# Token factors of a normalisation: seven one-column matmuls replaced by a diagonal read on the vector engine

## The chip, the cores and the metric

The kernel runs on the 8 cores of one Trainium2 chip. The cores exchange nothing: each computes 128 of the 1024 tokens of the output and recomputes what it needs of earlier tokens (704 columns). The metric is the device time in microseconds (us) of the slowest core, as a median over runs.

Of the engines of a core, TensorE (PE; PEld is its loading of weights) multiplies, VectorE (DVE), ScalarE (ACT) and GpSimd (POOL) work element by element, and SyncE (SP) issues the loads of weights from HBM.

## What is computed

One layer in float32 with D_MODEL 1024: a feed-forward block, a mixer of two branches (a causal convolution and a dilated attention in three head groups), a second feed-forward block and a last normalisation. The part that matters here is the normalisation ahead of the mixer:

```python
def rmsnorm(x, g):
    xf = x.astype(jnp.float32)
    y = xf * lax.rsqrt(jnp.mean(xf * xf, axis=-1, keepdims=True) + EPS)
    return (y * g.astype(jnp.float32)).astype(x.dtype)

x = x + 0.5 * swiglu_ffn(rmsnorm(x, ffn1_norm[l]), ffn1_w_gate[l], ffn1_w_up[l], ffn1_w_down[l])
h = rmsnorm(x, mix_norm[l])
proj = h @ w_in[l]
u_conv, q, k, v, g_conv, g_attn = jnp.split(proj, split_at, axis=-1)
...
mixed = jax.nn.sigmoid(g_conv) * y_conv + jax.nn.sigmoid(g_attn) * y_attn
x = x + mixed @ w_o[l]
x = x + 0.5 * swiglu_ffn(rmsnorm(x, ffn2_norm[l]), ffn2_w_gate[l], ffn2_w_up[l], ffn2_w_down[l])
return rmsnorm(x, final_norm)
```

The factor of a token, 1/sqrt(mean + EPS), is applied only behind the projection, to its result.

## The kernel before

The activations lie with features on partitions and the 704 tokens of a core along the free axis. Every product with a weight is made of three matmuls: weight and activation are split into a rounded part (`w_hi`, `h_hi`) and a rest (`w_lo`, `h_lo`). The weights come in slabs of 128x1024. For each slab, ACT writes `w_hi` from `raw` (line 1145, first instruction), DVE the rest `w_lo` (line 1463), and both rings hold five slabs. So ACT may write slab s only when PE has opened slab s - 5 + 1, and `at_slab(s)` on ACT and DVE means that all slabs up to s + 4 are done first. Each engine runs its instructions in the order in which they are written; semaphores tie the engines together.

Behind the first feed-forward block, the mixer begins in this order on PE: two value slabs of head group 2, then the statistics, then eight transposes of the own tokens (line 770), the third value slab, the U stage (16 slabs, eight rounds `i` of a gate slab and a value slab for the convolution, results of 128x288), the fourth value slab, the Q stage (12 slabs for the queries), and the K stage (12 slabs for the keys).

The factors exist in two forms. In the row form, `rstd` (it lies in `scores_odd`), all 128 partitions hold the same 704 values: two matmuls of `mean_ones` with `acc`, the sum of squares that POOL has made (line 636), give the mean on each partition. ACT takes the root (line 1247), DVE the reciprocal (line 1679). DVE multiplies the results that have tokens along the free axis (U, keys) by this form. In the token form, `tok_rstd` (128x7), a column holds the factors of a block of 128 tokens, one on each partition. ACT uses a column of it as its per-partition scale where tokens lie on partitions: `keep_values` (line 1259), `keep_queries` (line 1279), and half of it for the output gates (line 1344). Before, it comes from PE too: for each of seven blocks a matmul with `acc` as the loaded weight and one column of `mean_ones` as the moving side (line 765; the trace shows each matmul in float32 as two), then root and reciprocal on 7 columns (lines 1249 and 1680).

In a round of the U stage DVE splits a slab, scales the gate result (`u_gate`), splits a second slab, scales the value result (`u_val`, both line 1719), and in rounds 2 to 5 makes ten steps of the depthwise convolution (`conv_steps`, line 1705). ACT takes the sigmoid of `u_gate`, POOL multiplies both to `z`. PE may write the results of round i only when `u_scaled` says that round i - 2 has been read.

Of the kernel before, what the change touches and what calls it, by code (L numbers as in the profile page):

```python
# [53 lines left out]
KEYS = sum(hi - lo for lo, hi in SPAN)  # L54
KEY_AT = (0, 384, 768, KEYS)

TOKEN_BLOCKS = (0, P, 2 * P, 3 * P, NEAR, NEAR + P, NEAR + 2 * P)
FIRST_BLOCK = (4, 1, 0)
OWN_BLOCK = 3

# [156 lines left out]
def build_block(nc, first_in, x_in, w_slabs, taps_in, consts, slopes_in, dists, final_gain, out):  # L217
    with ExitStack() as ctx:
# [137 lines left out]
        def quarter(b):  # L356
# [60 lines left out]
            sem("wo_ready"), sem("x2_made"), sem("x2_turned"), sem("h2_rounded"), sem("h2_ready"))  # L417
        row_squared, row_summed, row_rooted, row_inverted = (
            sem("row_squared"), sem("row_summed"), sem("row_rooted"), sem("row_inverted"))
        root_table = sem("root_table")  # L420
        gate2_ready, gate2_act, up2_ready, f2_made = (
            sem("gate2_ready"), sem("gate2_act"), sem("up2_ready"), sem("f2_made"))
        f2_turned, f2_rounded, f2_ready = sem("f2_turned"), sem("f2_rounded"), sem("f2_ready")
# [131 lines left out]
        @block.gpsimd  # L555
        def _(pool):
            p = nc.gpsimd

            for i in range(KT):
                pool.wait_ge(squared, KT + i + 1)  # L560
                if i == 0:

                    pool.wait_ge(mean_ready, 1)
                    pool.wait_ge(w_made, FT - PLAIN)
                    p.tensor_copy(acc[:, :], squares2[:, i % 2]).then_inc(square_added, 1)
                else:
                    pool.wait_ge(square_added, i)
                    p.tensor_tensor(acc[:, :], acc[:, :], squares2[:, i % 2], ALU.add).then_inc(square_added, 1)


            pool.wait_ge(prep_ready, 2 * KT)
            pool.wait_ge(rstd_ready, 3)
            own = slice(OWN, OWN + P)
            p.tensor_copy(own_hi[:, :, :], h_hi[:, :, own].bitcast(F32)).then_inc(own_made, 1)
            p.tensor_copy(own_lo[:, :, :], h_lo[:, :, own].bitcast(F32)).then_inc(own_made, 1)


            for i in range(KT):
                pool.wait_ge(u_gated, i + 1)
                pool.wait_ge(u_scaled, 2 * i + 2)  # L580
                p.tensor_tensor(z[:, i].rearrange("p s j -> p (s j)"), u_val[:, i % 2], u_gate[:, i % 2],
                                ALU.mult).then_inc(z_made, 1)


            pool.wait_ge(o_ready, SLOTS)
            pool.wait_ge(gates_ready, 4)
            pool.dma_start(gain_row[:, :], final_gain.to_broadcast([P, D_MODEL])).then_inc(gain_loaded, 16)
# [3 lines left out]
        def _(pe):  # L591
# [168 lines left out]


            pe.wait_ge(down_added, N_DOWN1)
            statistics(1, lambda h: bank(4 + h)[:, 0:PART])
            for b, t in enumerate(TOKEN_BLOCKS):
                end = pe.matmul(bank(4)[:, PART + b:PART + b + 1], acc[:, t:t + P], mean_ones[:, 0:1],
                                start=True, stop=True)
            end.then_inc(mean_ready, 1)

            for d in range(KT):
                end = pe.transpose(bank(6 + d // 4)[:, cols(d % 4)], x_t[:, d, OWN:OWN + P], ident)  # L770
# [4 lines left out]
            for i in range(KT):  # L775
                for w in range(2):
                    s, b = S_U + 2 * i + w, U_BANK[i % 2][w]
                    if i == 0:

                        pe.wait_ge(prep_ready, 2 * KT)  # L780
                        pe.wait_ge(rooted, 4)
                    elif i == 1:
                        pe.wait_ge(x_own_made, 2)
                    else:
                        pe.wait_ge(u_scaled, 2 * (i - 2) + w + 1)
                    pe.wait_ge(slab_split, s + 1)
                    for k in range(KT):
                        first, end = products(two(bank(b)[:, 0:2 * CONV_EACH]), weights(s, cols(k)),
                                              (conv_columns(h_hi[:, k]), conv_columns(h_lo[:, k])), k == 0, k == KT - 1)
                        if k == 0:  # L790
                            opened(s, first)
                    end.then_inc(u_ready, 1)
# [307 lines left out]
        def _(act):  # L1100
# [145 lines left out]
            for h in range(2):  # L1246
                a.activation(rstd[:, h * PART:(h + 1) * PART], bank(4 + h)[:, 0:PART], ACT.Sqrt,
                             bias=eps[:, :]).then_inc(rooted, 1)
            a.activation(tok_rstd[:, :], bank(4)[:, PART:PART + len(TOKEN_BLOCKS)], ACT.Sqrt,
                         bias=eps[:, :]).then_inc(rooted, 1)  # L1250
            act.wait_ge(x_turned, 1)
            for h in range(2):
                a.activation(x_own[:, h * 512:(h + 1) * 512], bank(6 + h), ACT.Copy).then_inc(x_own_made, 1)
# [11 lines left out]
                act.wait_ge(u_scaled, 2 * i + 1)  # L1265
                a.activation(u_gate[:, i % 2], u_gate[:, i % 2], ACT.Sigmoid).then_inc(u_gated, 1)
            at_slab(S_V[2][3])
            act.wait_ge(rstd_ready, 3)
            keep_values(2, 0)

            def keep_queries(g):
# [171 lines left out]
        def _(dve):  # L1443
# [23 lines left out]
            def at_slab(s):  # L1467
                split_until(s + N_W)
# [206 lines left out]
                        split_until((j + 1) // 2 + 1)  # L1675

            at_slab(S_V[2][1])
            dve.wait_ge(rooted, 4)
            v.reciprocal(rstd[:, :], rstd[:, :]).then_inc(rstd_ready, 1)
            v.reciprocal(tok_rstd[:, :], tok_rstd[:, :]).then_inc(rstd_ready, 1)  # L1680
            dve.wait_ge(rstd_ready, 3)
            v.tensor_scalar(half_rstd[:, :], tok_rstd[:, OWN_BLOCK:OWN_BLOCK + 1], 0.5, None, ALU.mult).then_inc(half_made, 1)

            conv_done = [0]

# [25 lines left out]
            for i in range(KT):  # L1711
                at_slab(S_U + 2 * i)
                for w, dst in enumerate((u_gate, u_val)):
# [3 lines left out]
                    if i >= 2:  # L1717
                        dve.wait_ge(z_made, i - 1)
                    v.tensor_tensor(two(dst[:, i % 2]), two(bank(U_BANK[i % 2][w])[:, 0:2 * CONV_EACH]),
                                    conv_columns(rstd[:, :]), ALU.mult).then_inc(u_scaled, 1)  # L1720
                if 2 <= i < 6:

                    conv_steps(10)
            at_slab(S_V[2][3])
            conv_steps(10)

# [377 lines left out]
```

## Time and profile before

| what | value |
|---|---|
| median of 3 runs | 847.17 us (847.16 to 862.38) |
| profiled execution, time of the slowest core | 846.68 us |
| its span, from the first instruction to the last (core 7) | 844.7 us |
| spans of the eight cores | 841.3 to 844.7 us |
| mean granted clock of TensorE, by core | 0.996 to 1.000 |
| busy: PE, PEld, DVE, ACT, POOL | 834.6, 788.5, 673.0, 395.7, 27.3 us |

The span is that of the core which sets the time; some 2 us lie around it. A busy share is an average over all stages, and PE's busy time counts pipelined matmuls, whose ends overlap. Whether an engine has time left in a stage is read from its idle gaps there, and what a wait is worth from the engine that ends last.

### The profile page before, as it was taken

To read this page: it belongs to the slowest core of one execution; us is meant where nothing else is said; L and a number is where in the kernel's file an instruction comes from. 1 tells how busy PE (TensorE), PEld (TensorE's weight loads), DVE (VectorE), ACT (ScalarE), POOL (GpSimd) and SP (SyncE) were. 2 spreads that over 40 slices of the span, in tenths; PEclk is the share of its full clock that TensorE was granted. 3 is DMA by queue.
4 is the path that set the end of the run, shared out by engine and by line. 5 is a ranking of instruction groups with operands and counts; after the bars stand their busy time and mean duration, and the time that the engine had idled before them with its cause. 6 is when DMAs were issued, how large, how long until landed. Compare 5 with 4: busy or idle time off the path is not lost.

```text
span 844.7 us, 12426 instructions; the slowest of 8 cores (841.3 to 844.7 us)
## 1 busy us (share of the span) xinstructions
PE 834.6 (99%) x4942; PEld 788.5 (93%) x4942; DVE 673.0 (80%) x988; ACT 395.7 (47%) x492; POOL 27.3 (3%) x23
## 2 busy tenths in 40 slices
PE   8999999999999999999999999999999999999997
PEld 7999999999999999999999989988997888988886
DVE  4889987756677677775776976967999997999997
ACT  5534343413323324431443344465224579788885
POOL 0000000000000000000000431100000000000000
PEclk9999999999999999999999999999999999999999
DMA  8320231411322322151115124458332399999992
GB/s 243 109 99 1 100 88 63 150 50 50 100 64 87 100 63 88 50 151 50 50 54 196 51 100 181 151 201 253 114 130 100 122 310 312 300 344 342 345 331 87
DMA packets 21225, 122.07 MB, mean 145 GB/s; under 512 B 2480, under 2 KB 2864, under 8 KB 9392
## 3 DMA queue, kind: packets, MB, share of 16 engines
q1 hardware_dynamic: 20016, 118.57, 41.9%
q10 hardware_dynamic: 1008, 2.19, 0.8%
q8 instruction: 40, 0.66, 0.3%
q0 software_dynamic: 144, 0.52, 0.3%
q14 instruction: 17, 0.14, 0.1%
HBM read 120.74 MB, written 0.52 MB: 144 GB/s over the span
## 4 chain that ended last, share of the span: by engine, by line
PE 91%; DVE 4%; ACT 2%; DMA 1%; issue 1%; SPq 0%; DVEq 0%; ACTq 0%
PE ps L594 11%; PE ps L596 11%; PE ps L595 11%; PE ps L682 10%; PE ps L685 9%; PE ps L686 9%; PE ps L628 9%; PE ps L624 8%; PE ps L626 8%; DVE w_lo L1463 2%; DMA raw<-w_slabs 1%; PE ps L875 1%; PE ps L900 1%; ACT w_hi L1145 1%; PE ps L890 0%
## 5 line engine op out<-in xcount | busy, mean ns | idle before, releaser
L1131 ACT ACTIVATE w_hi<-raw 128x1024 fp32r<-128x1024 f32 (+2 forms) x112 | 101.1, 908 | 158.9 <-PE ps L682 62.7
L1454 DVE TENSOR_TENSOR w_lo<-raw,w_hi 128x1024 fp32r<-128x1024 f32 (+2 forms) x112 | 115.7, 1039 | 45.4 <-ACT w_hi L1131 44.7
L1145 ACT ACTIVATE w_hi<-raw 128x1024 fp32r<-128x1024 f32 x88 | 92.2, 1057 | 81.6 <-PE ps L594 77.5
L1463 DVE TENSOR_TENSOR w_lo<-raw,w_hi 128x1024 fp32r<-128x1024 f32 x88 | 107.7, 1237 | 19.8 <-ACT w_hi L1145 19.0
L624 PE MATMUL ps<-f_hi,w_hi 128*128 128x352 f32 x352 | 112.2, 321 | 0.0
L626 PE MATMUL ps<-f_lo,w_hi 128*128 128x352 f32 x352 | 112.1, 321 | 0.0
L682 PE MATMUL ps<-h_hi,w_hi 128*128 128x352 f32 x288 | 92.7, 322 | 0.0
L685 PE MATMUL ps<-h_lo,w_hi 128*128 128x352 f32 x288 | 92.6, 322 | 0.0
L686 PE MATMUL ps<-h_hi,w_lo 128*128 128x352 f32 x288 | 92.5, 321 | 0.0
L628 PE MATMUL ps<-f_hi,w_lo 128*128 128x352 f32 x352 | 85.0, 323 | 0.0
L594 PE MATMUL ps<-h_hi,w_hi 128*128 128x288 f32 (+2 forms) x224 | 71.7, 320 | 0.0
L596 PE MATMUL ps<-h_hi,w_lo 128*128 128x288 f32 (+2 forms) x224 | 71.5, 319 | 0.0
L595 PE MATMUL ps<-h_lo,w_hi 128*128 128x288 f32 (+2 forms) x224 | 71.5, 319 | 0.0
L682 PE MATMUL ps<-t_hi,w_hi 128*128 128x352 f32 x216 | 69.7, 323 | 0.0
L686 PE MATMUL ps<-t_hi,w_lo 128*128 128x352 f32 x216 | 69.3, 321 | 0.0
L685 PE MATMUL ps<-t_lo,w_hi 128*128 128x352 f32 x216 | 69.2, 320 | 0.0
L594 PE MATMUL ps<-w_hi,h_hi 128*128 128x512 f32 (+1 forms) x176 | 68.6, 390 | 0.0
L596 PE MATMUL ps<-w_hi,h_lo 128*128 128x512 f32 (+1 forms) x176 | 67.0, 381 | 0.0
L1705 DVE SCALAR_TENSOR_TENSOR y<-z,taps,y 128x128 f32<-128x128 f32 x240 | 67.0, 350 | 0.0
L595 PE MATMUL ps<-w_lo,h_hi 128*128 128x512 f32 (+1 forms) x176 | 66.9, 380 | 0.0
L624 PEld LDWEIGHTS ps<-f_hi,w_hi 128*128 128x128 f32 x352 | 66.1, 188 | 0.6 <-DVE f_lo L1557 0.3
L626 PEld LDWEIGHTS ps<-f_lo,w_hi 128*128 128x128 f32 x352 | 66.1, 188 | 0.0
(224 smaller groups left out, 1771.5 us busy)
## 6 DMA issues: line engine op xcount, KB each, us to landing
raw<-w_slabs SPq DMA_DIRECT2D x59, 1024.0 KB, 5.5
raw<-w_slabs SPq DMA_DIRECT2D x18, 768.0 KB, 6.5
key_raw<-w_slabs SPq DMA_DIRECT2D x12, 1024.0 KB, 21.1
late_raw<-w_slabs SPq DMA_DIRECT2D x10, 1024.0 KB, 19.7
last_raw<-w_slabs SPq DMA_DIRECT2D x6, 1024.0 KB, 26.3
raw<-w_slabs SPq DMA_DIRECT2D x20, 256.0 KB, 5.1
later_raw<-w_slabs SPq DMA_DIRECT2D x3, 1024.0 KB, 22.2
value_raw<-w_slabs SPq DMA_DIRECT2D x2, 1024.0 KB, 14.6
```

The lines of the kernel that those rows point to most:

```text
L594: first = pe.matmul(dst, left[0], right[0], start=start, stop=False)
L595: pe.matmul(dst, left[0], right[1], start=False, stop=False)
L596: return first, pe.matmul(dst, left[1], right[0], start=False, stop=stop)
L624: at = pe.matmul(dst[h], hi, m_hi[:, part[h]], start=start, stop=False)
L626: pe.matmul(dst[h], hi, m_lo[:, part[h]], start=False, stop=False)
L628: end = pe.matmul(dst[h], lo, m_hi[:, part[h]], start=False, stop=stop)
L682: at = pe.matmul(dst, hi, m_hi[:, k], start=start and k == 0, stop=False)
L685: pe.matmul(dst, hi, m_lo[:, k], start=False, stop=False)
L686: end = pe.matmul(dst, lo, m_hi[:, k], start=False, stop=stop and k == 3)
L1131: a.activation(ringed(w_hi, first, n, wide), staged(d, at, n, wide), ACT.Copy).then_inc(granule_rounded, n)
L1454: v.tensor_tensor(ringed(w_lo, first, n, wide), staged(d, at, n, wide), ringed(w_hi, first, n, wide).bitcast(F32), ALU.subtract).then_inc( ...
L1463: v.tensor_tensor(ring_slab(w_lo, s), raw_slab(s), ring_slab(w_hi, s).bitcast(F32), ALU.subtract).then_inc(slab_split, 1)
```

## The change

The seven one-column matmuls go, and with them ACT's root and DVE's reciprocal of their result. DVE makes the token form from the row form instead: for a block it multiplies the 128x128 piece of `rstd` by the identity matrix `ident` and lets the instruction sum along the free axis into a column of `tok_rstd` (`accum_out`); what is left on partition p is the factor of token p of the block. The product itself goes into `ln_rstd`, which is not in use yet. One such instruction stands behind `u_val` in each of rounds 2 to 6, two in round 7, and `half_rstd` follows them.

```diff
-TOKEN_BLOCKS = (0, P, 2 * P, 3 * P, NEAR, NEAR + P, NEAR + 2 * P)
+TOKEN_BLOCKS = tuple(slice(_t, _t + P) for _t in (0, P, 2 * P, 3 * P, NEAR, NEAR + P, NEAR + 2 * P))
+TOKEN_FROM = (0, 0, 0, 1, 2, 3, 4, 5, 7)
...
-            pool.wait_ge(rstd_ready, 3)
+            pool.wait_ge(rstd_ready, 2)
...
-            statistics(1, lambda h: bank(4 + h)[:, 0:PART])
-            for b, t in enumerate(TOKEN_BLOCKS):
-                end = pe.matmul(bank(4)[:, PART + b:PART + b + 1], acc[:, t:t + P], mean_ones[:, 0:1],
-                                start=True, stop=True)
-            end.then_inc(mean_ready, 1)
+            statistics(1, lambda h: bank(4 + h)[:, 0:PART]).then_inc(mean_ready, 1)
...
-                        pe.wait_ge(rooted, 4)
+                        pe.wait_ge(rooted, 3)
...
-            a.activation(tok_rstd[:, :], bank(4)[:, PART:PART + len(TOKEN_BLOCKS)], ACT.Sqrt,
-                         bias=eps[:, :]).then_inc(rooted, 1)
...
-            act.wait_ge(rstd_ready, 3)
+            act.wait_ge(token_made, len(TOKEN_BLOCKS))
             keep_values(2, 0)
...
-            dve.wait_ge(rooted, 4)
+            dve.wait_ge(rooted, 3)
             v.reciprocal(rstd[:, :], rstd[:, :]).then_inc(rstd_ready, 1)
-            v.reciprocal(tok_rstd[:, :], tok_rstd[:, :]).then_inc(rstd_ready, 1)
-            dve.wait_ge(rstd_ready, 3)
-            v.tensor_scalar(half_rstd[:, :], tok_rstd[:, OWN_BLOCK:OWN_BLOCK + 1], 0.5, None, ALU.mult).then_inc(half_made, 1)
+            dve.wait_ge(rstd_ready, 2)
+            dve.wait_ge(const_loaded, 16)
+
+            def token_factor(b):
+
+                if b:
+                    dve.wait_ge(token_made, b)
+                v.scalar_tensor_tensor(ln_rstd[:, :], rstd[:, TOKEN_BLOCKS[b]], 1.0, ident, ALU.mult, ALU.mult,
+                                       accum_out=tok_rstd[:, b:b + 1]).then_inc(token_made, 1)
...
+                for b in range(TOKEN_FROM[i], TOKEN_FROM[i + 1]):
+                    token_factor(b)
                 if 2 <= i < 6:
 
                     conv_steps(10)
+            dve.wait_ge(token_made, len(TOKEN_BLOCKS))
+            v.tensor_scalar(half_rstd[:, :], tok_rstd[:, OWN_BLOCK:OWN_BLOCK + 1], 0.5, None, ALU.mult).then_inc(half_made, 1)
```

On PE, at the statistics, the kernel before has this order (the waits of an instruction stand in brackets):

```order
L636 MATMUL ps<-acc,const 128x352 [waits square_added,const_loaded,down_added]
L636 MATMUL ps<-acc,const 128x352
L765 MATMUL ps<-const,acc 128x1 x7
L770 MATMUL ps<-const,x_and_norms 128x128 x8
L594 MATMUL ps<-w_hi,h_hi 128x512 [waits prep_ready,slab_split]
```

In the changed kernel, whose line numbers differ by a few, the same place on PE reads:

```order
L637 MATMUL ps<-acc,const 128x352 [waits square_added,const_loaded,down_added]
L637 MATMUL ps<-acc,const 128x352
L767 MATMUL ps<-const,x_and_norms 128x128 x8
L595 MATMUL ps<-w_hi,h_hi 128x512 [waits prep_ready,slab_split]
L596 MATMUL ps<-w_lo,h_hi 128x512
```

The transposes follow the statistics directly; nothing else on PE differs. On DVE, the last round of the U stage and what follows it, in the kernel before:

```order
L1463 TENSOR_TENSOR w_lo<-raw,w_hi 128x1024 [waits slab_rounded]
L1719 TENSOR_TENSOR u_gate<-ps,scores_odd 128x288 [waits z_made,u_ready]
L1463 TENSOR_TENSOR w_lo<-raw,w_hi 128x1024 [waits slab_rounded]
L1719 TENSOR_TENSOR u_val<-ps,scores_odd 128x288 [waits z_made,u_ready]
L1463 TENSOR_TENSOR w_lo<-raw,w_hi 128x1024 [waits slab_rounded]
L1705 SCALAR_TENSOR_TENSOR y<-z,taps,y 128x128 [waits conv_step] x10
```

And the same place on DVE in the changed kernel:

```order
L1458 TENSOR_TENSOR w_lo<-raw,w_hi 128x1024 [waits slab_rounded]
L1720 TENSOR_TENSOR u_gate<-ps,scores_odd 128x288 [waits z_made,u_ready]
L1458 TENSOR_TENSOR w_lo<-raw,w_hi 128x1024 [waits slab_rounded]
L1720 TENSOR_TENSOR u_val<-ps,scores_odd 128x288 [waits z_made,u_ready]
L1682 SCALAR_TENSOR_TENSOR ln_rstd,tok_rstd<-scores_odd,const 128x128 [waits token_made] x2
L1728 TENSOR_SCALAR half_rstd<-tok_rstd 128x1 [waits token_made]
L1458 TENSOR_TENSOR w_lo<-raw,w_hi 128x1024 [waits slab_rounded]
L1706 SCALAR_TENSOR_TENSOR y<-z,taps,y 128x128 [waits conv_step] x10
```

Between `u_val` and the next split stand now two token instructions and `half_rstd`; in rounds 2 to 6 one token instruction stands behind `u_val`, ahead of the round's convolution steps. On ACT the root of 128x7 is gone, and the first `keep_values` waits for `token_made` where it waited for `rstd_ready`.

## Rows read from the trace of the kernel before

**Rows 1.** The page: engines' busy time, and DMA's busy tenths in 40 slices.
```profile
PE 834.6 (99%) x4942; PEld 788.5 (93%) x4942; DVE 673.0 (80%) x988; ACT 395.7 (47%) x492; POOL 27.3 (3%) x23
DMA  8320231411322322151115124458332399999992
```

**Rows 2.** Waits of PE, two of four: who waited for whom, us, times, longest.
```profile
PE ps L651 <- ACT h_hi L1163: 1.9, 1, 1.9
...
PE ps L1002 <- DVE h_lo L1853: 0.7, 1, 0.7
```

**Rows 3.** PE in time at the statistics: start, us, engine, line, instruction.
```profile
495.54 1.35 PE L636 MATMUL ps<-acc,const 128*128 128x352 f32 x4
496.72 1.62 PE L765 MATMUL ps<-const,acc 128*128 128x1 f32 x14
498.20 1.07 PE L770 MATMUL ps<-const,x_and_norms 128*128 128x128 f32 x8
```

**Rows 4.** PEld in time, the same place.
```profile
496.43 1.83 PEld L765 LDWEIGHTS ps<-const,acc 128*128 128x128 f32 x14
498.09 0.94 PEld L770 LDWEIGHTS ps<-const,x_and_norms 128*128 128x128 f32 x8
```

**Rows 5.** The chain that ended last, there: start, its share in us, what.
```profile
496.89 1.46 PE ps L765 x14
```

**Rows 6.** ACT in time: the row root, and the first use of the token form.
```profile
498.38 1.00 ACT L1247 ACTIVATE scores_odd<-ps,eps 128x352 f32<-128x352 f32 x2 [5.23 <-PE ps L765]
...
559.45 2.67 ACT L1259 ACTIVATE v_tok<-ps,tok_rstd 128x512 f32<-128x512 f32 x4 [2.12 <-PE ps L596]
```

**Rows 7.** DVE in time: the reciprocals, then rounds 3 to 7 and behind.
```profile
499.57 4.55 DVE L1679 RECIPROCAL scores_odd<-scores_odd 128x704 f32<-128x704 f32 x1 [4.69 <-ACT tok_rstd L1249]
...
504.22 0.15 DVE L1682 TENSOR_SCALAR half_rstd<-tok_rstd 128x1 f32<-128x1 f32 x1
...
530.38 0.46 DVE L1719 TENSOR_TENSOR u_val<-ps,scores_odd 128x288 f32<-128x288 f32 x1 [0.17 <-PE ps L596]
530.76 3.29 DVE L1705 SCALAR_TENSOR_TENSOR y<-z,taps,y 128x128 f32<-128x128 f32 x10
...
536.78 0.46 DVE L1719 TENSOR_TENSOR u_val<-ps,scores_odd 128x288 f32<-128x288 f32 x1
...
540.36 1.22 DVE L1463 TENSOR_TENSOR w_lo<-raw,w_hi 128x1024 fp32r<-128x1024 f32 x1
...
550.87 1.23 DVE L1463 TENSOR_TENSOR w_lo<-raw,w_hi 128x1024 fp32r<-128x1024 f32 x1 [0.83 <-ACT w_hi L1145]
552.78 0.46 DVE L1719 TENSOR_TENSOR u_gate<-ps,scores_odd 128x288 f32<-128x288 f32 x1 [0.69 <-PE ps L596]
...
555.98 0.46 DVE L1719 TENSOR_TENSOR u_val<-ps,scores_odd 128x288 f32<-128x288 f32 x1 [0.69 <-PE ps L596]
557.37 1.23 DVE L1463 TENSOR_TENSOR w_lo<-raw,w_hi 128x1024 fp32r<-128x1024 f32 x1 [0.93 <-ACT w_hi L1145]
558.51 2.71 DVE L1705 SCALAR_TENSOR_TENSOR y<-z,taps,y 128x128 f32<-128x128 f32 x10
563.10 5.06 DVE L1463 TENSOR_TENSOR w_lo<-raw,w_hi 128x1024 fp32r<-128x1024 f32 x4 [1.88 <-ACT w_hi L1145]
```

**Rows 8.** Single lines: durations in ns, least, median, most.
```profile
L1705 DVE SCALAR_TENSOR_TENSOR y<-z,taps,y x240: 329/343/925, 525.4 to 686.4; 128x128 f32<-128x128 f32 x120
L1301 ACT ACTIVATION_READ_ACCUMULATOR scores_odd<-scores_odd,neg_max x2: 185/186/186, 660.7 to 693.7; 128x1 f32 x2
```

**Rows 9.** PE, DVE and ACT in time, at slabs that PE opens later.
```profile
549.38 0.29 PE L594 MATMUL ps<-h_hi,w_hi 128*128 128x288 f32 x1
...
575.11 2.01 ACT L1145 ACTIVATE w_hi<-raw 128x1024 fp32r<-128x1024 f32 x2 [1.50 <-DMA raw<-w_slabs]
...
576.20 2.36 DVE L1463 TENSOR_TENSOR w_lo<-raw,w_hi 128x1024 fp32r<-128x1024 f32 x2 [2.21 <-ACT w_hi L1145]
...
578.53 0.48 PE L594 MATMUL ps<-h_hi,w_hi 128*128 128x512 f32 x1
```

More of the change, by code:

```diff
@@ L419, in build_block @@
             sem("row_squared"), sem("row_summed"), sem("row_rooted"), sem("row_inverted"))
-        root_table = sem("root_table")
+        root_table, token_made = sem("root_table"), sem("token_made")
         gate2_ready, gate2_act, up2_ready, f2_made = (
```

## The prediction

> **What bounds the kernel now.** I read the busy times first: PE is busy for 99% of the span, DVE for 80%, ACT for 47% [rows 1]. A share alone says little, so the second view is what PE waited for. There are four kinds of wait in the whole span: three belong to the opening and the first tiles of the first feed-forward block, the longest 1.9 us, and the fourth, line 1002 with 0.7 us, lies behind the attention [rows 2]. From the statistics at 495 us to the end of the K stage PE waits for nobody. So whatever PE no longer does there moves everything behind it forward by that time, as long as DVE, ACT and the loads, which run ahead of PE, stay ahead. That is the question: what the fourteen small matmuls cost PE, and whether the work that DVE takes over makes anything late for PE.
>
> **What PE no longer does.** The seven matmuls of line 765 are fourteen in the trace. Their first begins at 496.72, and the first transpose of line 770 at 498.20 [rows 3], so they hold PE's stream for 1.48 us. The chain that ended last gives them 1.46 us [rows 5]. Their weight loads go from 496.43 to 498.09, when the first load of the transposes begins [rows 4]: 1.66 us, or 0.119 us for each of 14. Both readings are the same work at two places of PE. What sets the pace is the load, since a moving side of one column has nothing to stream. The first of these loads lies beside the last matmul of line 636, though, and in the changed kernel the first load of the transposes takes that place; so the transposes begin at about 496.7 and not at 496.5, and I take 1.5 us, with 1.66 as the upper bound. A lower bound from the rows is nothing at all, if something else would hold the transposes; I find nothing that would. Their input is made before PE comes there, since the statistics wait for the same sums, and the third value slab behind them is one of the six that DVE splits ahead of the reciprocal: DVE had been idle for 4.69 us when that began at 499.57 [rows 7], so since 494.9.
>
> The Trainium skill speaks against this price in one place: TensorE: Matmul & The Clock Gate, section Back-to-back issue gap, has a table in which a matmul of 1 to 64 columns takes about 60 cycles, some 25 ns. By that, the fourteen would cost an estimated 0.35 us. The same page, section LDWEIGHTS (loading the stationary operand), gives 128 columns of weights at 1.2 GHz, an estimated 107 ns each. The row's 119 ns agrees with the second rule and not with the first.
>
> **The statistics end earlier.** ACT's row root started at 498.38, released by line 765 [rows 6]; now it is released by line 636, some 1.5 us earlier, like PE. ACT drops the small root, DVE the small reciprocal and, for now, the half: the reciprocal of the row form, 4.55 us long from 499.57 [rows 7], begins perhaps 1.7 us earlier. POOL, which copies the own columns behind it, gains the same. None of this is on PE's path, so it counts zero. SP's queue has no edit: its loads go out when DVE has split the slab that lay in their place.
>
> **What DVE takes over.** Seven products of 128x128 with a sum along the free axis, and no row of the trace shows this form on DVE. The nearest row is a convolution step, the same operation on the same shape: 343 ns as a median, 925 at most, and ten in a row take 2.71 to 3.29 us, 0.27 to 0.33 each, since they overlap [rows 7, 8]. What the sum adds is open. ACT's reading of an accumulator took 186 ns [rows 8]. I bound the token instruction by 0.27 and 0.925 + 0.186 = 1.11 us and take 0.45, near the median step plus half a reading. The wait for the token before it costs nothing in rounds 2 to 6, since that one is a round old; in round 7 the second of the pair stands right behind the first.
>
> Where does it fall? A round of the U stage takes PE 6.40 us: `u_val` begins at 530.38 in round 3 and at 536.78 in round 4 [rows 7]. DVE's work in a round with convolution steps nearly fills it: its idle time ahead of `u_val` is 0.17 us in round 3, and in round 4 the view shows none [rows 7]. I take 0.1. So a token instruction of 0.45 us does not fit. DVE falls behind by some 0.35 us a round, in rounds 2 to 5, which is 1.4 us by round 6. Behind DVE then wait the sigmoid on ACT, the product on POOL, the next split, and the load that takes the split slab's place. What hides the lag is that the rings run ahead. The split that begins at 540.36 and ends at 541.58 is of the slab that PE opens at 549.38 [rows 7, 9]; 7.8 us lie between. That slab's matmuls also write over what `u_gate` reads in round 5, next on DVE and 0.46 us long, so by some 542.1, 7.3 us ahead. So PE would be late only if DVE fell behind by more than 7.3 us.
>
> Rounds 6 and 7 have no convolution steps, and there DVE idles 0.83 and 0.69 us in turn ahead of splits and scalings, from the split at 550.87 to `u_val` at 555.98 two of each, 3.0 us in all [rows 7]. The lag is made up there, but for the pair of round 7. `u_val` ended at 556.44; the pair and `half_rstd` (0.15, as at 504.22 [rows 7]) take 0.45 + 0.45 + 0.15 = 1.05 us, up to 557.5, and the split that stood at 557.37 starts 0.1 us later. The next split waited 1.88 us at 563.10, so this lag is gone too. On ACT, `keep_values` began at 559.45, released by PE [rows 6]. The last token is ready 2.1 us ahead of that, and at the upper bound of 1.11 us each still 0.8 us ahead. DVE's added work counts zero.
>
> **The sum** is -1.5 us for every core, so the slowest stays the slowest. Against the profiled execution: 846.68 - 1.5 = 845.2 us. That execution lies 0.5 us below the median of the runs, 847.17, so the forecast for the median is 847.17 - 1.5 = **845.7 us**.
>
> **Rivals.** First, the gain is given back to the loads. The slabs at the start of the K stage are close: ACT waited 1.50 us for one to land at 575.11, DVE ended its split at 577.4, and PE opened it at 578.53 [rows 9], so only 1.1 us of lead are left. From about 700 us on the DMA engines are nearly full [rows 1]. If loads landed at the same absolute times as before, PE would come 1.5 us earlier, wait 0.4 us in the K stage, and, if the last stage is held too, get nothing: 847.2 us. For it speaks that all cores stream at once. Against it: each load goes out when a split frees its place, the splits follow PE's pace, and so the whole train moves with PE; in the U stage (slices 25 to 27) the DMA engines are four to five tenths busy [rows 1], so no queue ties the loads behind to the ones ahead. And PE waited for no load in the span.
>
> Second, the matmuls cost less than their place in the stream: part of the 1.48 us is the emptying of line 636's stream and the loading of the transposes, and both stay. If the eight loads of line 770, 0.94 us [rows 4], lie hidden beside line 765 now and show when it is gone, the gain is 1.48 - 0.94 = 0.54 us, and the kernel takes 846.6 us. For this speaks the difference of 0.2 us between the two readings above; against it, the loads of line 770 begin only where those of line 765 end [rows 4]. The table of the Trainium skill's page on TensorE, named above, points the same way.
>
> Third, slower: DVE becomes the bound of the U stage. If the sum made a token instruction far dearer, say 2.5 us, DVE would fall behind by 2.4 us in each of rounds 2 to 5, 9.6 us, and PE would wait for 9.6 - 7.3 = 2.3 us, giving 845.7 + 2.3 = 848.0 us. PE begins to wait above some 1.9 us each, and all of the gain is lost at 2.3. The pair in round 7 decides at about the same point: `keep_values` is late from 1.4 us each, and PE, with its 1.1 us of lead, from 2.0. The lean rounds [rows 7] speak for it; against it, the dearest of 240 convolution steps took 0.925 us.
>
> That the change doesn't do what it says is hardly a case: the order on PE lacks the matmuls.
>
> **How the numbers follow.** The forecast gets 0.77, the loads 0.12, the smaller price 0.06, DVE as the bound 0.05. The range holds the forecast with its bounds (1.66 and 1.3 us of gain, 845.5 to 845.9), the two rivals without a loss, and the scatter of executions: the spans of the cores differ by 3.4 us, and the profiled execution lay 0.5 us from the median, so I allow 1.5 us below: 844.0 to 847.5. Two per cent, 17 us, is about what a measurement of this kernel can tell from no change; every case lies well inside. Faster by over 2%: 0.01, within 2%: 0.98, slower: 0.01.
>
> **What the new profile would show.** The first transpose begins 0.1 to 0.3 us behind where line 765 began, and PE's instructions from there on stand about 1.5 us earlier relative to line 636. PE still has its four waits, and no new one from 495 to 700 us. The token instructions last 0.3 to 0.6 us, `u_val` in rounds 3 to 6 loses its idle time, DVE has caught up by round 7, and `keep_values` is still released by PE. I am wrong if PE waits for `slab_split` or `u_scaled` in the U stage, if ACT's wait ahead of `keep_values` names DVE, or if the K stage's first slab makes PE wait.

## The result, and the profile after

The changed kernel takes 845.1 us as the median of seven runs (844.0 to 845.5; 845.3 over all ten). The ratio to the kernel before is 0.9977, with a 95% interval from 0.9966 to 0.9988; of the 846.9 us that the kernel before took on that chip this is 1.9 us less, between 1.0 and 2.9. In a second comparison on another chip, told below, the ratio was 0.9981 (0.9971 to 0.9990), 1.6 us less. The forecast was 845.7 us and a gain of 1.5 us. (In some executions, and in all on a third chip, where the last four kernels below were run first, a part of the cores had a lower granted clock; those are left out of all ratios and, but for the median over all ten, of all times.)

The page of the changed kernel, its slowest core, answers to [rows 1]: the busy times of the engines are nearly the same, and so are the tenths of the DMA engines.

```profile
span 842.9 us, 12411 instructions; the slowest of 8 cores (839.7 to 842.9 us)
PE 831.3 (99%) x4928; PEld 784.9 (93%) x4928; DVE 675.3 (80%) x1001; ACT 395.6 (47%) x491; POOL 26.3 (3%) x23
DMA  7320321511322322141115125457332399999992
```

PE has 14 instructions fewer (4928 for 4942). At the statistics, PE in time on the same core, against [rows 3]:

```profile
495.31 1.35 PE L637 MATMUL ps<-acc,const 128*128 128x352 f32 x4
496.49 1.04 PE L767 MATMUL ps<-const,x_and_norms 128*128 128x128 f32 x8
497.28 0.48 PE L595 MATMUL ps<-w_hi,h_hi 128*128 128x512 f32 x1
```

From the first matmul of the statistics to the first transpose it is 1.18 us; it was 498.20 - 495.54 = 2.66. So the first transpose begins just where line 765 began, 496.72 - 495.54 = 1.18 us behind the statistics. The weight loads, against [rows 4], show that only the first of the eight loads of the transposes moved beside the statistics; then PE's loading stood for 0.15 us, and the other seven came:

```profile
496.19 0.14 PEld L767 LDWEIGHTS ps<-const,x_and_norms 128*128 128x128 f32 x1
496.49 0.80 PEld L767 LDWEIGHTS ps<-const,x_and_norms 128*128 128x128 f32 x7 [0.15 <-issue]
```

To see where else time went, PE's stream on each of the eight cores is cut at the starts of six of its instructions: the first matmul of the kernel, the first of the statistics, the first of the third value slab, the first query transpose, the first scores, the last matmul. Least and most of eight cores, us:

| stretch | before | after |
|---|---|---|
| opening and first feed-forward block, up to the statistics | 490.9 to 494.2 | 490.8 to 494.0 |
| statistics to third value slab | 3.49 | 1.97 to 1.98 |
| third value slab to query transposes (U stage in it) | 73.20 | 73.20 |
| query transposes to scores (K stage in it) | 66.10 | 66.10 on seven cores, 66.71 on core 7 |
| scores to the last matmul | 200.35 to 200.41 | 200.33 to 200.38 |

So the change is worth 3.49 - 1.97 = 1.52 us on every core, in the one place where it was made, and behind it seven cores lost nothing of it. The first stretch differs by 3 us between cores, in both kernels.

Not all of the gain lies in the spans. The time of a run is some 2 us longer than the span of its slowest core (from its first instruction to its last), and this rest is smaller in the changed kernel, in every run:

| kernel | runs | time of the run less the longest span, us |
|---|---|---|
| before | 17, second chip | 1.97 to 2.05 |
| changed | 7, first chip | 1.76 to 1.81 |
| changed | 8, second chip | 1.74 to 1.83 |
| changed, the seven matmuls put back (below) | 1 | 1.83 |
| before, the seven matmuls made twice (below) | 1 | 2.01 |

On the second chip the mean time fell from 846.78 to 845.06 us, by 1.72: the longest span by 1.51, the rest by 0.21. The 0.2 us come with the changed program and not with its lack of the seven matmuls, since the rest is 1.83 us with the matmuls put back. What they are, no trace shows, as none reaches beyond the span.

PE's waits in the whole span, on the slowest core (who waited for whom, us, times, longest), answer to [rows 2]. They lie in the opening and the first block, but for line 999 behind the attention:

```profile
PE ps L652 <- ACT h_hi L1160: 3.3, 2, 2.8
PE ps L644 <- DVE squares L1441: 1.3, 1, 1.3
PE ps L999 <- DVE h_lo L1858: 0.7, 1, 0.7
PE ps L625 <- DVE w_lo L1449: 0.5, 1, 0.5
```

Core 7 has one more behind the first block, and it is the K stage's first slab, the place of [rows 9]. PE in time there, and ACT ahead of it, waiting for a slab to land:

```profile
574.12 2.01 ACT L1142 ACTIVATE w_hi<-raw 128x1024 fp32r<-128x1024 f32 x2 [1.93 <-DMA raw<-w_slabs]
...
576.58 0.47 PE L595 MATMUL ps<-h_hi,w_hi 128*128 128x512 f32 x1 [0.39 <-DVE w_lo L1458]
```

What DVE took over, by line (ns, least, median, most; times of the first and last start), answers to [rows 8]:

```profile
L1682 DVE SCALAR_TENSOR_TENSOR ln_rstd<-scores_odd,const x7: 273/283/862, 522.6 to 554.9; 128x128 f32<-128x128 f32 x7
L1682 DVE DVE_READ_ACCUMULATOR ln_rstd<-scores_odd,const x7: 74/76/85, 522.8 to 555.7; 128x1 f32 x7
```

The sum is an instruction of its own. DVE in time in rounds 3 to 7, against [rows 7]:

```profile
528.64 0.45 DVE L1720 TENSOR_TENSOR u_val<-ps,scores_odd 128x288 f32<-128x288 f32 x1
529.01 0.28 DVE L1682 SCALAR_TENSOR_TENSOR ln_rstd<-scores_odd,const 128x128 f32<-128x128 f32 x1
529.22 0.08 DVE L1682 DVE_READ_ACCUMULATOR ln_rstd<-scores_odd,const 128x1 f32 x1
529.22 3.34 DVE L1706 SCALAR_TENSOR_TENSOR y<-z,taps,y 128x128 f32<-128x128 f32 x10
...
535.12 0.44 DVE L1720 TENSOR_TENSOR u_val<-ps,scores_odd 128x288 f32<-128x288 f32 x1
...
549.12 1.41 DVE L1458 TENSOR_TENSOR w_lo<-raw,w_hi 128x1024 fp32r<-128x1024 f32 x1 [0.42 <-ACT w_hi L1142]
...
554.61 0.28 DVE L1682 SCALAR_TENSOR_TENSOR ln_rstd<-scores_odd,const 128x128 f32<-128x128 f32 x1
...
554.93 0.86 DVE L1682 SCALAR_TENSOR_TENSOR ln_rstd<-scores_odd,const 128x128 f32<-128x128 f32 x1
...
555.84 0.15 DVE L1728 TENSOR_SCALAR half_rstd<-tok_rstd 128x1 f32<-128x1 f32 x1
```

A token instruction starts at 529.01 and the first convolution step behind it at 529.22: it takes 0.21 us of DVE's stream. A round takes DVE 535.12 - 528.64 = 6.48 us, for PE's 6.40, so it falls behind by 0.08 us a round, and at 549.12 it waits for ACT again. On ACT, `keep_values` still waits for PE, as in [rows 6]:

```profile
557.71 2.67 ACT L1254 ACTIVATE v_tok<-ps,tok_rstd 128x512 f32<-128x512 f32 x4 [2.12 <-PE ps L597]
```

### The profile page after: what moved, and what is told of

It reads as the page before. It is cut to its first block, busy times and chain, and to the rows that moved or that the text cites. A ratio compares the mean times of both kernels' runs of the same rounds, so it can differ in the third digit from the quotient of the medians.

```text
span 842.9 us, 12411 instructions; the slowest of 8 cores (839.7 to 842.9 us)
## 1 busy us (share of the span) xinstructions
PE 831.3 (99%) x4928; PEld 784.9 (93%) x4928; DVE 675.3 (80%) x1001; ACT 395.6 (47%) x491; POOL 26.3 (3%) x23
## 4 chain that ended last, share of the span: by engine, by line
PE 92%; DVE 4%; DMA 1%; ACT 1%; issue 1%; SPq 0%; DVEq 0%; ACTq 0%
PE ps L595 11%; PE ps L597 11%; PE ps L596 11%; PE ps L683 10%; PE ps L686 10%; PE ps L687 9%; PE ps L629 9%; PE ps L625 9%; PE ps L627 8%; DVE w_lo L1458 2%; DMA raw<-w_slabs 1%; PE ps L897 1%; PE ps L872 1%; PE ps L887 1%; ACT w_hi L1142 0%
```

## The experiments

Each was run on all eight cores; "stretch" is one of the table above. Of the first six kernels one run each is read; only the last two were timed in several.

**The matmuls alone.** The changed kernel, with the seven matmuls put back behind the statistics; nothing reads them.

```diff
-            statistics(1, lambda h: bank(4 + h)[:, 0:PART]).then_inc(mean_ready, 1)
+            statistics(1, lambda h: bank(4 + h)[:, 0:PART])
+            for b, t in enumerate(TOKEN_BLOCKS):
+                end = pe.matmul(bank(4)[:, PART + b:PART + b + 1], acc[:, t], mean_ones[:, 0:1],
+                                start=True, stop=True)
+            end.then_inc(mean_ready, 1)
```

> The changed kernel with the seven one-column matmuls put back on TensorE behind the statistics; nothing reads their result, and VectorE still makes the token factors. Theory (the gain is the stream time of these matmuls, and VectorE's added work is free): from the first matmul of the statistics to the first of the third value slab 3.49 us on every core, as before, in place of 1.97; from there to the first transpose of the queries 73.20 us, as before and after. Rival (part of the gain comes from the earlier release of the row root, or VectorE's work costs something): the first stretch stays under 3.4 us, or the second differs from 73.20.

Measured: 846.33 us, beside 847.12 for the kernel before on the same chip. The stretch of the statistics is 3.49 us on all eight cores, and the others are 73.20, 66.10 and 200.33 to 200.37. The price of the matmuls is the 1.52 us that the change gave, to a hundredth, and DVE's work, which was left in, adds nothing to these stretches. That the run is still 0.8 us below the kernel before is 0.2 us outside the spans, as in the table above, and 0.6 in the longest span, no more than the 3 us by which the opening differs between cores.

**The matmuls twice.** The kernel before, with each of the seven made two times.

```diff
-            for b, t in enumerate(TOKEN_BLOCKS):
+            for b, t in [*enumerate(TOKEN_BLOCKS)] * 2:
```

> The kernel before with each of the seven one-column matmuls done twice, 28 in the trace. Theory (each costs the pace of its weight load, 0.119 us, and the first hides beside the statistics): the stretch from the statistics to the third value slab grows from 3.49 us by 14 x 0.119 = 1.66 to 5.15 us. Rival (the price is mostly the emptying of the stream and the start of the transposes, paid once): it grows by less than 1 us. By the smaller price of 25 ns a matmul it would be 3.84 us.

Measured: 852.51 us. On cores 0, 6 and 7, whose windows show a granted clock of 1.00, the statistics' stretch is 5.05 us, 1.56 more than before, 0.111 for each of the 14 new loads, and the rest is unchanged. On the other five cores it is 5.37 to 6.37, and the next stretch is longer too, 73.85 to 75.17. On these five the granted clock fell. Core 1 in windows of 2 us (busy us of PE, PEld, DVE, ACT, POOL with counts, then the granted clock, the DMA share and GB/s):

```profile
498.00:500.00 2.00, 2.00 (x20) 2.00 (x20) 0.00 (x0) 0.00 (x0) 0.00 (x0) 1.00 0.99 418
500.00:502.00 2.00, 2.00 (x12) 2.00 (x12) 0.00 (x0) 0.48 (x2) 0.00 (x0) 0.55 0.05 12
502.00:504.00 2.00, 2.00 (x10) 1.81 (x9) 1.29 (x1) 1.35 (x5) 0.00 (x0) 0.50 0.00 0
504.00:506.00 2.00, 2.00 (x6) 1.59 (x5) 2.00 (x1) 1.36 (x2) 0.00 (x0) 0.50 0.00 0
506.00:510.00 4.00, 4.00 (x17) 3.18 (x16) 2.60 (x4) 0.00 (x0) 2.55 (x2) 0.87 0.00 0
```

From about 500 us on, in the last part of the 28 one-column matmuls, the granted clock is half, 1.2 GHz, for some 6 us, though PE's row has no idle time. A 512-column matmul then takes 0.63 us, where it takes 0.39 in the kernel before:

```profile
497.75 3.73 PE L765 MATMUL ps<-const,acc 128*128 128x1 f32 x28
501.34 1.95 PE L770 MATMUL ps<-const,x_and_norms 128*128 128x128 f32 x8
502.94 0.78 PE L594 MATMUL ps<-w_hi,h_hi 128*128 128x512 f32 x1
503.51 0.63 PE L595 MATMUL ps<-w_lo,h_hi 128*128 128x512 f32 x1
```

So 14 more cost 1.56 us where the clock stayed up and up to 4.8 us where it fell (2.84 and 1.97 in the two stretches of core 4). In the kernel before and the one with the seven put back, the windows at this place show 1.00 on all eight cores, and all have 3.49.

**The matmuls in two places.** To test that reading, the kernel with the seven put back got seven more behind the third value slab, as many as the kernel above has.

```diff
                         pe.wait_ge(rooted, 3)
+                        for n, t in [*enumerate(TOKEN_BLOCKS)] * (1 - w):
+                            pe.matmul(bank(4)[:, PART + n:PART + n + 1], acc[:, t], mean_ones[:, 0:1],
+                                      start=True, stop=True)
```

> The changed kernel with the seven one-column matmuls of the kernel before put back at the statistics and seven more of the same behind the third value slab, ahead of the U stage; nobody reads them. As many in all as in the kernel with twice the seven in one place, where five cores of eight took 0.3 to 1.3 us more at that place and 0.6 to 2.0 us more behind it than the count of the loads explains, at a granted clock of 0.5. Theory, the loss beyond the loads is TensorE's clock, which fell behind the long row of one-column matmuls, and a full slab between the two halves keeps it up: 3.49 us from the statistics to the third value slab, 73.20 + 1.5 = 74.7 us from there to the first query transposes, on all eight cores, granted clock 1.00 throughout. Rival, the loss is of the number of these matmuls: some cores show more than 74.9 us and a granted clock of 0.5 in a stretch near the U stage.

Measured: 848.96 us; 3.49 us on all eight cores, and the granted clock is 1.00 on each of them from 490 to 560 us. But the next stretch is 76.04 on all eight, not 74.7. Neither theory had this. PE in time on core 4: the fourteen take 505.23 - 503.75 = 1.48 us, as expected, and then the matmuls of the U stage go at another pace.

```profile
503.75 1.62 PE L784 MATMUL ps<-const,acc 128*128 128x1 f32 x14
505.23 0.38 PE L595 MATMUL ps<-h_hi,w_hi 128*128 128x288 f32 x1
...
506.54 0.30 PE L595 MATMUL ps<-h_hi,w_hi 128*128 128x288 f32 x1
...
508.59 0.30 PE L595 MATMUL ps<-h_hi,w_hi 128*128 128x288 f32 x1
```

From 506.54 to 508.59 there are 15 of them, 0.137 us each. In the changed kernel and the kernel before it is 0.133 throughout the stage, 3.20 us for the 24 of a slab; here every slab of the stage takes 3.28 (the first 3.36), 1.36 us in sixteen slabs, and the slab behind the stage is as ever. That the clock stayed up with the row split is what the windows of this run show; why the stage goes at the slower pace was not tried and stays open. It has no part in the changed kernel, whose U stage takes 73.20 with the same matmuls as before.

**DVE's token instructions, four and nine times.** The changed kernel, with each of those in rounds 2 to 5 made N times (N = 4, then 9). Nothing is left out.

```diff
+TOKEN_TIMES = (N, N, N, N, 1, 1, 1)
...
-                if b:
-                    dve.wait_ge(token_made, b)
-                v.scalar_tensor_tensor(...)
+                for n in range(sum(TOKEN_TIMES[:b]), sum(TOKEN_TIMES[:b + 1])):
+                    if n:
+                        dve.wait_ge(token_made, n)
+                    v.scalar_tensor_tensor(...)
```

> The changed kernel with each token instruction of rounds 2 to 5 done four times (rounds 6 and 7 unchanged). In the changed kernel a token takes 0.21 us of VectorE's stream and 0.32 with the wait for the one before. Theory (VectorE may fall behind by some 7.3 us before TensorE waits): a round of VectorE grows from 6.47 to 7.43 us, it is behind by some 4 us after round 5, and TensorE waits for nothing: 73.20 us from the third value slab to the first transpose of the queries. Rival (VectorE is already the bound of the U stage): three more tokens in four rounds, 3.8 us, show in full, 77.0 us.

Measured: 845.64 us; 1.97, 73.20 and 66.10 us on all eight cores, and no wait of PE from the statistics to the scores. DVE on core 0 shows what was hidden: rounds of 7.40 us.

```profile
527.61 0.44 DVE L1723 TENSOR_TENSOR u_val<-ps,scores_odd 128x288 f32<-128x288 f32 x1
...
535.01 0.45 DVE L1723 TENSOR_TENSOR u_val<-ps,scores_odd 128x288 f32<-128x288 f32 x1
```

DVE falls behind by 1.0 us a round, some 4 us in all, and PE does not notice.

> The same with nine times. A round of VectorE then takes 6.47 + 8 x 0.32 = 9.03 us against TensorE's 6.40. Theory: behind by 7.9 us when round 5's split ends and by 10.5 at round 6; beyond the lead of 7.3 to 7.8 us TensorE waits, 2.7 us in all by the fourth value slab: 75.9 us from the third value slab to the first transpose of the queries, with TensorE waiting for a split of VectorE. Rival (VectorE's lag never reaches TensorE): 73.20. Rival (each added token shows in full): 83.4.

Measured: 851.56 us; the stretch with the U stage is 77.10 to 78.11 us on the eight cores, for 73.20 before and 75.9 expected, and the next stretch is 66.10 to 67.76. DVE's rounds are 9.08 us on core 0 (`u_val` at 530.87 and 539.95), 2.68 behind PE's in each of four, 10.7 us. PE on core 0 waits twice in the stretch with the U stage, the second time at the fourth value slab:

```profile
547.06 0.29 PE L599 MATMUL ps<-h_hi,w_lo 128*128 128x288 f32 x1
548.02 0.40 PE L597 MATMUL ps<-h_hi,w_hi 128*128 128x288 f32 x1 [0.67 <-DVE u_gate L1723]
548.26 0.29 PE L598 MATMUL ps<-h_lo,w_hi 128*128 128x288 f32 x1
...
556.74 0.79 PE L597 MATMUL ps<-w_hi,h_hi 128*128 128x512 f32 x1 [2.06 <-DVE w_lo L1460]
```

The two waits are 2.7 us, as forecast, but core 0 lost 4.9 in this stretch. Two things come on top. A wait costs more than the idle time shown: from 547.06 to 548.26 are 1.20 us, where two matmuls take 0.27, so 0.93 are lost for 0.67 idle; the second wait cost 2.2 in the same way. Behind it the granted clock fell, and the slab's first eight matmuls cost 1.7 us more. On cores 2 and 3, which waited 1.89 us there, the clock stayed at 1.00 and the stretch is 77.1, with a third wait of 0.4 us in it. Windows of core 0 and of core 2:

```profile
555.00:560.00 5.00, 3.26 (x8) 2.58 (x9) 5.00 (x11) 2.34 (x3) 1.30 (x1) 0.68 0.15 31
...
555.00:560.00 5.00, 4.25 (x19) 3.55 (x20) 5.00 (x9) 3.04 (x5) 1.86 (x1) 1.00 0.64 210
```

Without the clock's part PE came 3.2 us late to the fourth value slab on core 0, where 10.7 less the lead of 7.3 us gives 3.4. So the rival "DVE becomes the bound" is real, and its threshold lies where the forecast has it (above four times the work, below nine), but the loss beyond it is larger than the waits alone.

**DVE late in round 7.** The last token instruction made 17 times; the edit is the one above with 17 as the last entry.

> The changed kernel with the last token instruction of round 7 made 17 times in a row, each waiting for the one before. Nothing is left out. By the trace of the changed kernel one such instruction behind another takes 0.32 us, so the sixteen more hold DVE's stream for 5.1 us, and behind them stand half_rstd, the next split and the scale of keep_values. Theory, a delay of DVE reaches PE only beyond the lead of the slab that it holds up: the next slab behind has a lead of some 2.4 us and the K stage's first slab one of 0.8 to 2 us by core, so PE waits 1 to 3 us in the Q and K stages together; from the third value slab to the first query transposes some 74.0 us instead of 73.20, from there to the first scores up to 67.5 instead of 66.10. ACT's wait ahead of keep_values names DVE. Rival A, DVE is never on the path: 73.20 and 66.10. Rival B, no cover at all: 5.1 us more in the two together.

Measured: 848.81 us. Each of the sixteen takes 0.334 us of DVE's stream, 5.3 us in all. `keep_values` on core 2 begins at 562.02 and names DVE, and PE waits for splits:

```profile
562.02 2.42 ACT L1256 ACTIVATE v_tok<-ps,tok_rstd 128x512 f32<-128x512 f32 x4 [5.60 <-DVE ln_rstd L1685]
```

```profile
PE ps L597 <- DVE w_lo L1460: 2.7, 2, 1.5
```

The stretches are 74.67 to 74.71 us and 66.30 to 67.88, so 1.5 and 0.2 to 1.8 us more: of the 5.3 us, PE sees 1.7 to 3.3, by core. The first is 0.7 more than expected, the second is up to 67.9 where up to 67.5 was expected. Neither rival holds. A delay at this place is covered by about 2 to 3.6 us, not by 7.

**The changed kernel again,** on a second chip, five rounds.

> The changed kernel once more, timed beside the kernel with the summed tiles and the kernel before on one chip. Theory of the prediction: the change is worth 1.5 us on every core and the rest of the 1.9 us measured is the scatter of the opening, so its ratio to the kernel before is 0.9982, and an interval that holds it. Rival: the change also speeds up something outside the stretch that the traces show, so the ratio is again 0.9977 or less and the interval leaves 0.9982 out.

Measured: 845.03 us as the median of eight, ratio 0.9981 (0.9971 to 0.9990). The stretches are 1.97 to 1.98, 73.20, 66.10 and 200.33 to 200.36 us on all eight cores, core 7 among them; the opening 491.7 to 494.6. The interval holds 0.9982, as the theory has it, and 0.9977 too, so it decides nothing. The spans and the rest outside them do: the spans gained the 1.5 us and nothing else, as the theory has it, but 0.21 us more were gained outside them (the table above). The rival is right in kind, though not with all of the 0.4 us.

**A further step of the same kind.** The mean over the channels takes PE eight matmuls, sixteen loads in the trace of the changed kernel (core 4, 1.78 us up to the next line):

```profile
689.26 1.95 PE L853 MATMUL ps<-y,const 128*128 128x128 f32 x16
691.04 0.50 PE L897 MATMUL ps<-p_t,v_tok 128*128 128x128 f32 x3
```

GpSimd has nothing to do there. It adds six of the eight tiles ahead, and PE takes three.

```diff
+            for i in range(1, PRESUMMED):
+                if i == 1 or i % 2 == 0:
+                    pool.wait_ge(conv_step, 2 * TAPS * (i // 2 + 1))
...
+                p.tensor_tensor(ln_rstd[:, :], ln_rstd[:, :] if i > 1 else y[:, 0, :], y[:, i, :],
+                                ALU.add).then_inc(tiles_added, 1)
...
-                for i in range(KT):
-                    end = pe.matmul(bank(LN_BANK)[:, 0:P], mean_ones, src[:, i, :], start=(i == 0), stop=(i == KT - 1))
+                first = PRESUMMED - 1 if done is y_mean_ready else 0
+                for i in range(first, KT):
+                    moving = ln_rstd[:, :] if first and i == first else src[:, i, :]
+                    end = pe.matmul(bank(LN_BANK)[:, 0:P], mean_ones, moving, start=(i == first), stop=(i == KT - 1))
```

> The changed kernel, and the mean over the channels of the convolution is made from three pieces instead of eight: GpSimd adds the first six of the eight tiles of y into one while the attention runs, so the first of the two rows of sixteen loads (1.78 us on PE, 0.111 us each) has six. Nothing is left out but the order of the sum. Theory, PE's stream is what bounds the kernel: ten loads less, 1.1 us less from the first scores to the last matmul, 199.25 us instead of 200.35, and 1.1 us less than the changed kernel in time, a ratio to the kernel before of about 0.9965. Rival, the sums are late on GpSimd or its port slows DVE: PE waits at the channel mean, and the gain is smaller or a loss; 200.35 or more.

Measured: 843.81 us as the median of seven, ratio to the kernel before 0.9969 (0.9958 to 0.9980); scores to the last matmul 199.22 to 199.26 us on all eight cores, 1.11 less than the changed kernel, and no new wait. PE in time on the slowest core, and GpSimd's last sums, 40 us ahead:

```profile
689.50 0.38 PE L867 MATMUL ps<-ln_rstd,const 128*128 128x128 f32 x2
689.72 0.61 PE L867 MATMUL ps<-y,const 128*128 128x128 f32 x4
690.16 2.06 PE L911 MATMUL ps<-p_t,v_tok 128*128 128x128 f32 x17
```

```profile
647.89 1.16 POOL L594 TENSOR_TENSOR ln_rstd<-ln_rstd,y 128x128 f32<-128x128 f32 x2 [29.31 <-DVE y L1721]
```

Six loads take 0.66 us instead of 1.78. This version is the fastest of those run; its interval overlaps that of the changed kernel, so that it beats the changed kernel rests on the 1.11 us in the traces.

## Why the prediction was right, and where it failed

**The price on PE was right.** The forecast took 1.5 us from 1.46, 1.48 and 1.66; taking the matmuls away gave 1.52 on eight cores, putting them back 1.52, doubling them 1.56 where the clock held. The first transpose begins where line 765 began, not 0.1 to 0.3 us behind it. The rival "smaller price" had the loads of the transposes come into view: one load moved beside the statistics and a gap of 0.15 us appeared, as [rows 4] had suggested, no more. The prediction set against this price the table of the Trainium skill, TensorE: Matmul & The Clock Gate, section Back-to-back issue gap, by which the fourteen would have been worth an estimated 0.35 us. That was no rival: the section says ahead of the table that its gaps are those of an isolated matmul and leave the loads out. The section LDWEIGHTS (loading the stationary operand) bears on this row, and its estimated 107 ns a load stand beside 106 to 111 measured (1.48 and 1.56 us for 14).

**DVE's work counts zero: right, by a margin that was mis-sized.** The token instruction was taken at 0.45 us and is 0.21 of DVE's stream; the sum is a read of 76 ns that overlaps its neighbours, not half of ACT's 186. The lag is 0.08 us a round and not 0.35. The second of the pair does cost 0.86 us, as the upper bound allowed, and it is covered. The lead of 7.3 us is bracketed by the four times (4 us behind, no wait) and the nine times (10.7 behind, PE 3.2 late). At the pair of round 7 the cover is thinner, as the working had it: with 5.3 us more there `keep_values` came 3.5 us late (on core 2 it began 6.96 us behind `u_val`'s start, in the changed kernel 557.71 - 554.23 = 3.48), and PE lost 1.7 to 3.3.

**The step that failed is the one from the sum to the measurement.** The prediction said that two per cent, 17 us, is about what a measurement of this kernel can tell from no change, and so it forecast a result that could not be told from none. No row stands behind the 17 us. The runs show a much finer scale: 17 runs of the kernel before on the second chip lie between 846.31 and 847.15 us, within 0.1%, and the interval of the ratio is some 0.1% wide to either side. A gain of 1.5 us, 0.18%, is outside it, on both chips. With the sum as it stood, the forecast should have been "faster, by a little that can be told".

**A term of the sum was put at nothing.** The sum takes -1.5 us from the span straight to the median, as if the 2 us around the span stayed as they are. They fell from 2.01 to 1.80 us as means on the second chip, 0.2 us more gain, for a reason that stays open. Of the 1.97 us between the two profiled executions, 1.52 lie in the statistics, 0.23 in the opening of the slowest core (494.21 us on core 7 before, 493.98 on core 4 after), and 0.2 outside the spans. The opening's part is no more than its scatter: it differs by 3 us between the cores of one run, and in the repeat the slowest core's was 494.65. So the 1.9 us timed on the first chip and the 1.6 on the second are 1.5 by the change of PE's stream, 0.2 outside the spans, and scatter.

**The rival "given back to the loads"** occurred in small, and by the prediction's own sign ("if the K stage's first slab makes PE wait") this point counts against the forecast: on one core of eight, core 7, PE waited for that slab, 0.39 us in the wait and 0.61 in the stretch. So "-1.5 us for every core" is wrong for core 7, which gained 0.9 in these stretches. It did not set the time, since its span was 0.24 us shorter than core 4's, and in the repeat no core had the wait. That the rival's price was 0.4 us too is luck: the price supposed that PE comes 1.5 us earlier, but by its shorter opening core 7 came 2.6 us earlier, and the split ended 1.0 us earlier. What the prediction overlooked is in its own rows and in the same trace. It took the DMA engines' share from slices 25 to 27, while the slab lies in slice 28 (570 to 591 us), which is 8 tenths busy [rows 1]; and its lead of 1.1 us was core 7's, where core 4 had 0.50 us (its split ended at 575.34, PE opened the slab at 575.84). That the whole train of loads moves with PE, which was the argument against this rival, is thus right on average and not for each load.

## What to carry to other kernels

A small matmul with a weight of its own costs the time of its weight load, 0.11 us here for each pass, however few columns it streams; where PE bounds the kernel, count loads and not columns, and ask which engine with idle time could make the same numbers. Before moving work to an engine that is full in the stage, find how far it runs ahead: the lead of its slabs (7.3 us in the U stage, 2 to 3.6 at its end) says how much it may fall behind, and one kernel with the work several times over says it surely. Read the lead on every core: at the K stage's first slab it was 0.5 us on one and 1.1 on another. And before saying what a measurement can tell, see how closely the runs repeat, and whether the time outside the spans is the same in both kernels.

## What the runs showed of the hardware

- At the end of 28 one-column matmuls in a row TensorE's granted clock fell to 0.50 on five cores of eight, though PE's row has no idle time; with 14 in a row, and with 14 in each of two places, it was 1.00 on all eight. On core 4 the 14 additional ones cost 3.3 us beyond their loads. (One run of each but the 14 in a row.)
- A wait of PE is dearer than its idle time: 0.93 us lost for 0.67 at a clock of 1.00. Behind 2.06 us of waiting the granted clock fell too, and the stretch lost 4.9 us on core 0 for 2.7 of waits; on two cores that waited 1.89 us it stayed at 1.00.
- DVE's sum along the free axis is a second instruction, 74 to 85 ns; the pair takes 0.21 us of the stream and 0.334 where each waits for the one before.
- The same product took 0.86 us instead of 0.28 while GpSimd multiplied u into `z`. On core 4 DVE's instruction ran from 554.93 to 555.79, GpSimd's from 554.84 to 555.65, as the line shows. The Trainium skill, SBUF — State Buffer, section SBUF: two separate sides, says that a VectorE instruction with two inputs in SBUF and a GpSimd instruction that reads SBUF share a port pair, and that the one that starts first holds it for its whole length. This row agrees: DVE's ended 0.14 us behind GpSimd's, 0.58 us longer than without.

```profile
554.84 0.81 POOL L582 TENSOR_TENSOR z<-u_val,u_gate 128x288 f32<-128x288 f32 x1 [5.39 <-DVE u_val L1720]
```

- The 384 matmuls of the U stage have two steady paces at a granted clock of 1.00, 0.133 and 0.137 us. In the one run with seven small matmuls just ahead of the stage it went at the slower pace on all eight cores; the cause is open.
